# Layer 1's memory projections in quarters, and a rearranged end of the expert stages, in a two-layer decoder trunk

### What is the reference?

```python
for i in range(2):
    h = rms_norm(x, norm_mix_g[i])
    y = hgrn_conv_mixer(h, ...) if i == 0 else diff_attention(h, ...)   # 8 heads of 2 x 64, values of 128
    x = x + y
    h = rms_norm(x, norm_xattn_g[i])
    k, v = split(mem_n @ wkv[i], 2)          # the memory projections: 256 x 1024 by 1024 x 2048
    s = einsum('bshd,bmhd->bhsm', h @ wq[i], k) * 256 ** -0.5
    x = x + (softmax(s) @ v) @ wo[i]
    h = rms_norm(x, norm_ffn_g[i])
    for e in range(16):                      # gate is 0 for experts that a token did not choose
        x = x + gate[:, e:e+1] * ((silu(h @ w1[e]) * (h @ w3[e])) @ w2[e])
return rms_norm(x, final_norm_g)
```

### Which lines change?

Layer 1 uses the quarters too: the attention steps take 2, 2, 1, 2, 1, 2, 1 and 0 of them, three follow the last step, and two stand in the norm and the softmax of layer 1's cross attention, as in layer 0. Unit 9 of layer 1 is loaded into `extra`, and the ring slots of units 10 to 15 move with that. ScalarE reads units 7 and 8 later, and units 8 and 9 behind the square root of the output norm. In both expert stages the last expert's y goes to bank 4, VectorE takes the turned tiles of expert 15 ahead of the low part of expert 14, `keep_clock(8, 6)` stands ahead of the last scatter, and the scatter signals its first block by itself. The declaration of the semaphore `first_block` is cut.

```diff
 UNIT_SLOTS = ((0, 1, 2, 3, 4, 5, 1, 2, 3, None, 4, 5, 0, 1, 2, 3),
-              (0, 1, 4, 5, 2, 3, 0, 1, 4, 5, 2, 3, 0, 1, 4, 5))
+              (0, 1, 4, 5, 2, 3, 0, 1, 4, None, 5, 2, 3, 0, 1, 4))
 CONV_SLOT = 0
...
         BANKS = (4, 6, 7, 0, 1, 2, 3, 5)
+
+        def y_bank(e):
+            return bank(5 if e < NE - 1 else 4)
         def read_count(L, u):
...
     sp.wait_ge(proj_done, u - SLOTS + 2 if u < 9 else u - SLOTS + 1 if u < 12 else u - SLOTS)
+elif (L, u) == (1, 9):
+    sp.wait_ge(y_done, NE - 1)
 elif u >= SLOTS:
-    sp.wait_ge(proj_done, L * PROJ + u - SLOTS + 1)
+    sp.wait_ge(proj_done, L * PROJ + u - SLOTS + (u < 9))
 elif L > 0:
...
 load_w13(L, 2)
-if L == 0:
-    sp.wait_ge(late_done, 2)
+sp.wait_ge(late_done, 2 * (L + 1))
 load_w2(L, 2)
...
         read_unit_T(1, u, kmem[:, 4 * (u - 6):4 * (u - 5), :])
+    elif u == 8:
+        read_unit(1, u, vmem[:, :, 0:512])
     else:
-        read_unit(1, u, vmem[:, :, 512 * (u - 8):512 * (u - 7)])
+        act.wait_ge(proj_done, PROJ + 10)
+        own.inc(s.activation(vmem[:, 0, 512:1024], pair(PROJ + 9)[:, 0, :], ACT.Copy), proj_read_act)
 def mixer1():
...
     "p (h a b) -> p h a b", h=2, b=P), ACT.Copy), dat_read)
-if j % 2 == 1 and j < DH - 1:
-    read_memory(6 + j // 2)
+if j in (1, 4):
+    read_memory(6 + j // 4)
 act.wait_ge(do_done, j + 1)
...
 own.inc(s.activation(odsq, od[:, :, :], ACT.Square), o_sq)
-read_memory(9)
...
 own.inc(s.activation(ort, oms, ACT.Sqrt), ort_ready)
+read_memory(8)
+read_memory(9)
 for b in range(4):
...
 act.wait_ge(y_done, L * NE + e + 1)
-own.inc(s.activation(yhi[0:64, j, :], bank(5)[0:64, :], ACT.Copy, scale=slot_gate[j][0:64, :]),
+own.inc(s.activation(yhi[0:64, j, :], y_bank(e)[0:64, :], ACT.Copy, scale=slot_gate[j][0:64, :]),
         ysb_ready)
-own.inc(s.activation(yhi[64:P, 1 - j, :], bank(5)[64:P, :], ACT.Copy, scale=slot_gate[j][64:P, :]),
+own.inc(s.activation(yhi[64:P, 1 - j, :], y_bank(e)[64:P, :], ACT.Copy, scale=slot_gate[j][64:P, :]),
         ysb_ready)
...
                     step(v.tensor_scalar(dst[:, 1, :], src[:, 1, :], rs[:, 1:2], None, ALU.mult), xs_dve)
-                if n == N_XA0:
-                    read_late(0)
-
-            def read_late(i):
-
-                dve.wait_ge(late_done, i + 1)
+                if n in (N_XA0, N_XA1):
+                    read_late(n != N_XA0, 0)
+
+            def read_late(L, i):
+
+                dve.wait_ge(late_done, 2 * L + i + 1)
                 own.inc(v.tensor_copy(vmem[:, 1, 512 + i * S:512 + (i + 1) * S], bank(2 * i)[:, 0:S]), late_read)
...
                             xrc[:, 2 * c:2 * c + 2].unsqueeze(2).to_broadcast([P, 2, M]), ALU.mult), xp_ready)
-if L == 0:
-    read_late(1)
+read_late(L, 1)
 for b_ in range(4):
...
 dve.wait_ge(ysb_ready, 2 * (L * NE + e) + at_ // 64 + 1)
-own.inc(v.scalar_tensor_tensor(out=ylo[rows, i, :], in0=bank(5)[rows, :],
+own.inc(v.scalar_tensor_tensor(out=ylo[rows, i, :], in0=y_bank(e)[rows, :],
                                scalar=slot_gate[j][rows, :],
...
     further(e)
-    if e >= 1:
+    if 1 <= e < NE - 1:
...
 take_turns(NE - 1)
+low_y(NE - 2)
 low_y(NE - 1)
-dve.wait_ge(scatter_done, (NE // 2) * (L + 1))
 for b_ in range(TB):
+    if b_ == 0:
+        dve.wait_ge(first_block, (NE // 2) * (L + 1))
+    else:
+        dve.wait_ge(scatter_done, (NE // 2) * (L + 1))
     own.inc(v.tensor_tensor(x[:, b_, :].rearrange("p (c n) -> p c n", c=2),
...
     pe.wait_ge(lo_ready, 4)
-if n == N_XA0:
-    late_quarter(0)
+if n in (N_XA0, N_XA1):
+    late_quarter(n != N_XA0, 0)
     keep_clock(4)
...
                     ins.then_inc(piece_used if k < KD - 1 else proj_done, 1)
-            def unit(L, u, src, transposed, part=None):
-
-
-                pj = L * PROJ + u
-                if pj >= 2:
-                    wait_read(pe, *divmod(pj - 2, PROJ))
-                pe.wait_ge(landed[slot(L, u)], arrival(L, u))
-                w = ring[:, slot(L, u), :].rearrange("p (k n) -> p k n", k=KD)
-                dst = pair(pj)
-                if transposed:
-                    for f in range(4) if part is None else (2 * part, 2 * part + 1):
-                        for k in range(KD):
-                            ins = t.matmul(dst[:, f // 2, (f % 2) * S:(f % 2 + 1) * S], w[:, k, f * P:(f + 1) * P],
-                                           src[:, k, :], start=(k == 0), stop=(k == KD - 1))
+            def memory_quarter(L, u, q, dst=None):
+
+                s_, pj = slot(L, u), L * PROJ + u
+                w = (extra[:, :] if s_ is None else ring[:, s_, :]).rearrange("p (k n) -> p k n", k=KD)
+                wait_read(pe, *divmod(pj - 2, PROJ))
+                if s_ is None:
+                    pe.wait_ge(extra_in, 16 * (6 * L + 1))
                 else:
-                    for b in range(TB) if part is None else (part,):
-                        for k in range(KD):
-                            ins = t.matmul(dst[:, b, :], src[:, k, b * P:(b + 1) * P], w[:, k, :],
-                                           start=(k == 0), stop=(k == KD - 1))
-                if part != 0:
-                    ins.then_inc(proj_done, 1)
-
-            def memory_quarter(u, q, dst=None):
-
-                w, arrived = (extra[:, :], extra_in) if slot(0, u) is None else (ring[:, slot(0, u), :], landed[slot(0, u)])
-                w = w.rearrange("p (k n) -> p k n", k=KD)
-                wait_read(pe, 0, u - 2)
-                pe.wait_ge(arrived, 16 if slot(0, u) is None else arrival(0, u))
+                    pe.wait_ge(landed[s_], arrival(L, u))
+                o_ = pair(pj)[:, q // 2, (q % 2) * S:(q % 2 + 1) * S] if dst is None else dst
...
                     if u < 8:
-                        ins = t.matmul(pair(u)[:, q // 2, (q % 2) * S:(q % 2 + 1) * S], w[:, k, q * P:(q + 1) * P],
-                                       memT[:, k, :], start=(k == 0), stop=(k == KD - 1))
+                        ins = t.matmul(o_, w[:, k, q * P:(q + 1) * P], memT[:, k, :], start=(k == 0), stop=(k == KD - 1))
                     else:
-                        o_ = pair(u)[:, q // 2, (q % 2) * S:(q % 2 + 1) * S] if dst is None else dst
                         ins = t.matmul(o_, memT[:, k, (q // 2) * P:(q // 2 + 1) * P], w[:, k, (q % 2) * S:(q % 2 + 1) * S],
...
                     ins.then_inc(proj_done, 1)
-            def late_quarter(i):
-
-                wait_read(pe, 0, (10, 13)[i])
-                memory_quarter(9, 2 + i, bank(2 * i)[:, 0:S])
+            def late_quarter(L, i):
+
+                wait_read(pe, L, (10, 13)[i])
+                memory_quarter(L, 9, 2 + i, bank(2 * i)[:, 0:S])
             def mixer0():
...
     for _ in range(n):
-        memory_quarter(*quarters.pop(0))
+        memory_quarter(0, *quarters.pop(0))
 for lev, n in enumerate((2, 1, 2, 1, 2, 1, 1)):
...
                 pe.wait_ge(t5_ready, 1)
+                quarters = [(6 + i // 4, i % 4) for i in range(14)]
+
+                def fill(n):
+
+                    for _ in range(n):
+                        memory_quarter(1, *quarters.pop(0))
+
...
                     hp, i = j // 2, j % 2
-                    if j + 1 < DH:
-                        unit(1, 6 + j // 2, memT, j < 4, part=i)
+                    fill((2, 2, 1, 2, 1, 2, 1, 0)[j])
                     pe.wait_ge(da_ready, 2 * j + 2)
...
     ins.then_inc(do_done, 1)
-unit(1, 9, memT, False, part=1)
-keep_clock(14)
+fill(3)
+keep_clock(4)
 pe.wait_ge(do_read, DH)
...
 norm_T(n)
-if L == 0:
-    pe.wait_ge(late_read, 1)
+pe.wait_ge(late_read, 2 * L + 1)
 split_unit(L, 12, T_XA, True, True)
...
     ins.then_inc(xsc_done, 1)
-if L == 0:
-    late_quarter(1)
+late_quarter(L, 1)
 for c in range(4):
...
 pe.wait_ge(xpt_read, 4 * (L + 1))
-pe.wait_ge(late_read, 2)
+pe.wait_ge(late_read, 2 * (L + 1))
 for f in range(KD):
...
                            start=False, stop=False, skip_group_check=True)
-ins.then_inc(scatter_done, 1)
+    ins.then_inc(scatter_done if b else first_block, 1)
...
 if e % 3 == 2:
-    pe.wait_ge(extra_in, 16 * (5 * L + e // 3 + 2))
+    pe.wait_ge(extra_in, 16 * (6 * L + e // 3 + 2))
 else:
...
     pe.wait_ge(hturn_ready, L * NE + e + 1)
-    if e >= 1:
+    if 1 <= e < NE - 1:
...
     wait_w2(e)
-    second(e, hturn, bank(5), e % 2, y_done)
+    second(e, hturn, y_bank(e), e % 2, y_done)
 def more(e):
...
 second_expert(NE - 1)
+keep_clock(8, 6)
 scatter_pair(NE // 2 - 1)
```

More of the change, by code:

```diff
@@ L326, in build @@
             more_turned more_turns_read more_out more_out_read more_done more_step base_ready hi_split lo_split
-            dense_ready gathered hd_act hd_dve hd_pad gate_ready ylo_ready late_done late_read tail_zero u_ready shifted_in taps_done more_picks_read""".split()
+            dense_ready gathered hd_act hd_dve hd_pad gate_ready first_block ylo_ready late_done late_read tail_zero u_ready shifted_in taps_done more_picks_read""".split()
         (x_in, mem_in, small_in, mixc_in, early_in, t5_stored, t5_in, fgain_in, out_done, piece_hi, piece_lo,
```

(2 more changed lines are left out.)

### Where does the old version spend its time?

How to read it: one execution, slowest core, us unless ns; L and a number is a source line. 1 busy time by engine, 2 the same in 40 slices (tenths; PEclk the granted TensorE clock), 3 DMA queues, 4 the chain that set the end, 5 groups by cost and what they waited for, 6 DMA issues and landing times.

```text
span 1060.8 us, 15995 instructions
## 1 busy us (share of the span) xinstructions
PE 981.5 (93%) x6360; PEld 700.8 (66%) x6360; DVE 350.7 (33%) x723; ACT 343.8 (32%) x598; POOL 307.3 (29%) x293
## 2 busy tenths in 40 slices
PE   5999998999889999978799999899898999999994
PEld 4987987798655555544399786479775555455451
DVE  3251464213453333322310043421336333233234
ACT  5655313545511111111355533444551111111012
POOL 3875642754310000000168500175340000001000
PEclk9999999999989999999899999999998999999997
DMA  9994532421739999999985532332264999999941
GB/s 347 394 274 159 190 128 79 159 107 54 281 154 425 424 422 428 423 427 422 394 292 167 179 132 91 147 133 107 79 235 182 399 424 428 426 422 425 417 159 40
DMA packets 54678, 280.47 MB, mean 264 GB/s; under 512 B 2472, under 2 KB 3504, under 8 KB 38064
## 3 DMA queue, kind: packets, MB, share of 16 engines
q1 hardware_dynamic: 53088, 276.55, 66.2%
q10 hardware_dynamic: 1488, 2.48, 0.7%
HBM read 275.62 MB, written 1.06 MB: 261 GB/s over the span
## 4 chain that ended last, share of the span: by engine, by line
PE 79%; DMA 8%; DVE 6%; ACT 4%; issue 1%; POOL 1%; DVEq 0%; ACTq 0%; SPq 0%; POOLq 0%
PE ps L1470 24%; PE ps L1770 20%; PE ps L1799 10%; DMA ring<-in_moe_w 7%; PE ps L1808 3%; PE ps L1486 3%; PE ps L1504 3%; PE ps L1491 3%; PE ps L1715 1%; PE ps L1442 1%; PE ps L1560 1%; PE ps L1699 1%; PE ps L1754 1%; PE ps L1542 1%; PE ps L1508 1%
## 5 line engine op out<-in xcount | busy, mean ns | idle before, releaser
L654 POOL TENSOR_TENSOR arena_r<-ring,arena_r 128x512 fp32r<-128x512 f32 x112 | 145.5, 1310 | 192.5 <-ACT arena_r L704 186.3
L1770 PE MATMUL ps<-ring,arena 128*64 128x256 f32 x1536 | 175.2, 381 | 5.4 <-DMA ring<-in_moe_w 5.4
L1770 PEld LDWEIGHTS ps<-ring,arena 128*64 128x64 f32 x1536 | 111.0, 137 | 69.4 <-issue 21.7
L617 POOL COPY arena<-arena 128x256 f32 x64 | 24.0, 403 | 404.8 <-PE ps L1770 327.6
L654 POOL TENSOR_TENSOR vmem_r<-ring,kmem_r 128x512 fp32r<-128x512 f32 x80 | 106.5, 1347 | 81.8 <-ACT kmem_r L704 77.5
L1799 PE MATMUL ps<-ring,xs 128*64 128x512 f32 x384 | 91.1, 617 | 7.9 <-DVE xs L1328 4.5
L1342 DVE SCALAR_TENSOR_TENSOR hT_r<-ps,st,hT_r 64x512 fp32r<-64x512 f32 x64 | 48.0, 750 | 138.3 <-ACT hT_r L919 137.3
L704 ACT ACTIVATE arena_r<-ring 128x512 fp32r<-128x512 f32 x112 | 68.8, 631 | 65.5 <-PE ps L1470 65.5
L926 ACT ACTIVATE xs<-ps 128x256 f32<-128x256 f32 x32 | 12.3, 384 | 222.4 <-PE ps L1770 222.4
L1470 PE MATMUL ps<-arena_r,hT_r 128*128 128x512 f32 x256 | 70.7, 396 | 1.8 <-issue 1.8
L704 ACT ACTIVATE kmem_r<-ring 128x512 fp32r<-128x512 f32 x80 | 49.4, 630 | 56.2 <-PE ps L1470 56.0
(11 more groups left out here) (307 smaller groups left out, 1560.5 us busy)
## 6 DMA issues: line engine op xcount, KB each, us to landing
ring<-in_moe_w SPq DMA_DIRECT2D x66, 2048.0 KB, 19.6
spare<-in_moe_w SPq DMA_DIRECT2D x10, 2048.0 KB, 17.7
arena<-in_moe_w SPq DMA_DIRECT2D x10, 2048.0 KB, 22.7
extra<-in_moe_w SPq DMA_DIRECT2D x10, 2048.0 KB, 22.5
ring<-in_xa_wkv SPq DMA_DIRECT2D x7, 2048.0 KB, 11.0
ring<-in_even_w_in SPq DMA_DIRECT2D x6, 2048.0 KB, 20.8
ring<-in_odd_w_qkv SPq DMA_DIRECT2D x6, 2048.0 KB, 22.5
ring<-in_xa_wq SPq DMA_DIRECT2D x4, 2048.0 KB, 8.9
```

Source lines behind the costliest of these rows:

```text
L617: g_.tensor_copy(hsel[:, k, (e % 2) * CAP:(e % 2 + 1) * CAP], hd[:, k, bass.ds(at, CAP)]).then_inc(hsel_ready, 1)
L654: g_.tensor_tensor(lo, ring[:, slot(L, u), k * 512:(k + 1) * 512], hi.bitcast(F32), ALU.subtract).then_inc(piece_lo, 1)
L1770: ins = t.matmul(bank(to)[64 * c:64 * c + 64, r * S:(r + 1) * S], tokens[:, k, :], w[:, k, c, :], start=(k == 0), stop=(k == KD - 1))
```

### How long did it take before?

| | before |
|---|---|
| median of 3 runs (lowest to highest) | 1065.52 us (1061.62 to 1066.34) |
| the profiled execution, its span | 1062.6 us, 1060.8 us |
| TensorE (PE) busy | 981.5 us, 93% |
| VectorE (DVE), ScalarE (ACT), GpSimd (POOL) busy | 350.7, 343.8, 307.3 us |
| chain that ended last, by engine | PE 79%, DMA 8%, DVE 6%, ACT 4% |
| granted TensorE clock, mean | 0.976 |

### Faster or slower?

The edit saved 1.6% of the run time.

| | before | after |
|---|---|---|
| median of 4 runs (lowest to highest) | 1063.57 us (1057.37 to 1066.34) | 1044.43 us (1041.89 to 1045.56) |
| ratio, with its 95% interval | | 0.9838 (0.9807 to 0.9870) |
| the profiled execution, its span | 1062.6 us, 1060.8 us | 1045.56 us, 1043.7 us |

A forecast was written before the change was run, and what follows sets the result against it. TensorE was taken to bound the kernel where the change acts; 12.5 us less in layer 1's attention and cross attention plus 12 at both expert stages' ends made 24.5 us less, 1041 us, 8 in 10 between 1034 and 1051.

The forecast's parts named there:

- 12.5 us for the attention: Layer 1's attention and cross attention together: 12.5 us less, with the softmax's quarter already charged.
- 12 for the ends: Ends of both expert stages: 6.3 us less for one, layer 0's reading alike, put at 12 us for both.
- the attention steps: Layer 1's attention steps lose three of fourteen quarters, 10.3 us, less 1 us given back for too little filler.
- the end of the attention: Behind the last step: three quarters, 10.3 us, run beside the norm's own chain of 11.1 us instead of 12.3: 1.2 less.
- The strongest way to slower: Layer 1's attention, second half: starved TensorE at half clock, 25 us of work doubles, about 1072 us; slower by over 0.5%: 0.02.
- the clock terms: Each expert stage's end: second product 1.8 us and scatter 1.6 us shorter; two norms' transposes 3 us less together.
- two groups of transposes: Transposes of the output norm (3.60 us) and cross attention's norm (3.47): about 2 each with filler, 3 us less together.
- layer 0's end as a copy of layer 1's: End of layer 0's expert stage: reads like the other layer's 6.3 us gain, 12 us less for both.
- The quarter in the softmax: Softmax of layer 1's cross attention: the quarter placed there costs 1 us.
- The weight stream: Weight loads start from TensorE's own progress, so they should move along with the earlier work; no size given.

### Why was the prediction right in direction and its gain 7 us too high?

**Main cause.** The kernel is faster chiefly because layer 1's attention steps no longer carry filler that TensorE had no gap for. From the first scores to the output norm it took 79.6 us in all four traces with the memory projections in halves, and 71.1 in the three traces with the change's own distribution of quarters: 8.5 us. The work did not vanish: the three quarters moved to where TensorE before ran products that nobody reads and then waited, 3.19 and 2.40 us behind the last step, 3.20 and 1.96 us in the next norm, and to the softmax. The attention change alone measured 9.9 us (6.0 to 13.9), the rearranged ends alone 6.8 us (4.6 to 9.1); their sum, 16.7, agrees with the 17.2 us (13.8 to 20.5) measured for both. The forecast was 12.5 us for the attention and 12 for the ends (its 6.3 us an end, twice, is 12.6), so most of the miss lies in the ends.

**Right: the attention steps.** The forecast took three quarters of 3.44 us out of the steps and gave back 1 us for a last step without filler, 9.3 us. The steps went from 64.4 us (609.13 to 673.54) to 55.5 (608.15 to 663.61), 8.9 less. The turn of the last step waited 1.06 us for the softmax.

**Failed: the end of the attention, 1.2 us less.** The forecast compared three quarters at full clock, 10.3 us, with the norm's own chain, 11.1. The quarters took 12.0 us: after the pauses of the last step the granted clock was 0.67, and the first quarter took 5.30 us. So it is 12.9 us to the transposes instead of 12.3, 0.6 more and not 1.2 less. With one quarter moved into the last step the clock stayed up in the one execution taken: the quarters took 10.4 us, it was 11.2 us to the transposes, near the forecast's 10.3 and 11.1, and the stretch from the first scores was 3.0 us shorter. So the failed step is the last attention step, where the forecast counted 1 us of waiting and no fall of the clock. The strongest way to slower that it named, a starved TensorE at half clock, thus did act, over 5 us and not 25, and cost 1.7 us.

**Failed: the clock terms, the largest miss.** The forecast read how much the lowered clock cost from one trace, and counted it as paid in each execution: 1.8 and 1.6 us at each end of an expert stage, 6.8 for two, and 3 us in two groups of transposes. With nothing but the pauses of the ends filled, the old kernel gained 3.3 us (1.7 to 5.0). The same second product after the same 2.26 us of pause took 5.35 us in one trace and 3.65 in another. The output norm's transposes took 3.60 us in the trace before and 1.94 in the three other traces with the same code there; those of the cross attention's norm 3.47, 3.60, 2.06 and 2.06 in the four. Here is the output norm's group before, and in the old kernel with only the pauses of the ends filled, after the same wait:

```profile
685.83 3.60 PE L1679 MATMUL ps<-small,xs 128*128 128x128 f32 x16 [2.40 <-DVE xs L1195]
```

```profile
682.87 1.94 PE L1679 MATMUL ps<-small,xs 128*128 128x128 f32 x16 [2.40 <-DVE xs L1195]
```

The change brought both groups to the 2 us that the forecast named, 1.91 and 2.06, but against the mean of those four traces that is 1.2 us and not 3. So about 3.5 us of the 6.8 (1.8 to 5.1), and about 2 of the 3, were a bad draw of that one trace.

The Trainium skill, "TensorE: Matmul & The Clock Gate", section "What's actually happening", says that the two levels are 1.2 and 2.4 GHz and that the count of slow products at a kernel's start is "run-variable". The traces show such a spread in the middle of a kernel too: 16 products took 3.65 us in a stretch with a granted clock of 1.00 and 5.35 in one with 0.69, after equal pauses.

**Failed: layer 0's end as a copy of layer 1's.** The forecast gave both ends 6.3 us. Layer 1's stage, from the first expert product to the sums, went from 239.4 us to 233.3; with only the pauses filled it took 236.6. In layer 0 an earlier end put VectorE's sum of squares onto GpSimd's subtractions: 2.28 us instead of 1.23, and behind that, after a wait of 2.75 us instead of 2.60, the transposes took 3.56 us instead of 2.98. With the subtractions moved away the sum of squares took 1.23 us again. Against ends written as before whose clock stayed up, the rearranged end with attention as before gained next to nothing in layer 0: 224.0 us against 224.2 (attention changed, ends as before) and 224.4 (only the pauses filled), from the first expert product to the end of the next transposes. Against the trace before, where the clock fell, it gained 4.3.

The Trainium skill, "SBUF — State Buffer", section "Who interferes with whom", says that a VectorE instruction with two SBUF inputs contends with a GpSimd instruction that reads SBUF, that whoever comes first keeps the port pair, and that one with at most one SBUF input, outside the two-port modes, does not contend. The traces agree: the squares, both inputs in SBUF, waited; the two sums, one input in PSUM, took 2.35 us beside GpSimd and 2.35 in layer 1, where GpSimd was idle.

**Small terms.** The quarter in the softmax was put at 1 us; from the norm's transposes to the next norm's the kernel with the quarter takes 70.5 us, the one without 69.1 to 69.9, so 0.6 to 1.4. The weight stream was said to move along; in layer 0 it held the second product back by about 0.2 us, a wait of 0.74 us that ended with a DMA against 0.52 in layer 1 that ended with VectorE's copy.

**What stays open.** The first product of layer 0's experts came 3.5 us later after than before, with no change ahead of it. Over eight traces that start lies between 306.0 and 310.1 us, with no change ahead of it in any of the eight. The 3.5 us are in part a wait for a DMA transfer at 69.6 us, 1.62 us long after and absent before, which the old kernel with only its pauses filled shows too (1.35 us), and 2.1 us at a lower granted clock ahead of that start (0.74 instead of 0.86). So it is taken as a difference between executions; but the kernel before has only one trace, and the two earliest starts, 306.0 and 306.8, belong to the two kernels with neither the quarters nor the rearranged ends, so that a share of the program in it is not excluded.

### What carries over to other kernels?

Price a lowered clock from several executions, or by filling the pause in the old kernel, and not from one trace: what a pause of 2 us costs can be nothing or 1.7 us. Filler taken out of steps that TensorE bounds came back almost in full (8.9 of 10.3 us), less what the step without any gave back; leave one piece in the last step, where the pause also costs the products behind it. Before an earlier end is counted as gained, look at what its successor will then run beside, on VectorE and GpSimd above all.

### What did the runs show of the hardware that was not expected?

- The same code behind the same pause does not always meet the same clock: of six scatters behind an unfilled pause of 2.4 us five ran at the lower clock (3.42 to 3.67 us) and one did not (2.11); of four second products behind 2.26 us the two of one trace did (5.35) and the two of another did not (3.65).
- VectorE's sum of squares over 128x1024 f32, started while GpSimd subtracts from SBUF, ends 1.08 to 1.09 us after GpSimd does, in five traces, whether it started 0.2 or 1.2 us ahead of GpSimd's end: it waits and then takes nearly its usual time of 1.23 us. The sums from PSUM run beside the same subtractions unslowed.
- A filled pause can be worth nothing in the sum: ahead of the last scatter it shortened the scatter of each layer by 1.5 us and the kernel by nothing that could be measured (6.8 us faster with it, 7.8 without, each against the kernel before on its own chip, with intervals that overlap).
